# Rotary rows projected once, with their halves swapped by transfers, and head 0's projections moved into the layer norm's turns

**Trace summary.** The page is one execution under the profiler, slowest core; times in us unless marked ns, Lnnn a source line. Parts: engine busy times, 40 slices in busy tenths (PEclk is TensorE's granted clock), DMA queues, the critical chain, the costliest instruction groups (busy, mean ns, idle before and its releaser), DMA issues.

```text
span 2504.4 us, 40095 instructions; the slowest of 8 cores (2489.5 to 2504.4 us)
## 1 busy us (share of the span) xinstructions
PE 2231.8 (89%) x12347; PEld 1819.4 (73%) x12347; DVE 1337.0 (53%) x2521; ACT 925.9 (37%) x1611; POOL 477.5 (19%) x780
## 2 busy tenths in 40 slices
PE   6999999998889899999988998889989899898893
PEld 5755554467778787788887787777878788787772
DVE  5567777848886442465324444434444344444465
ACT  5478777847776354432111111111111111111155
POOL 0000000004441000001122222222222222222245
PEclk9999999999988999998899999999999999999997
DMA  8100001010102232116799999999999999999998
GB/s 243 30 26 13 13 18 38 1 41 27 42 26 77 85 102 86 51 76 219 223 338 336 338 336 337 339 336 333 336 334 338 338 337 338 328 339 334 338 329 293
DMA packets 105846, 508.12 MB, mean 203 GB/s; under 512 B 15573, under 2 KB 16618, under 8 KB 71274
## 3 DMA queue, kind: packets, MB, share of 16 engines
q0 software_dynamic: 90432, 461.78, 57.9%
q1 hardware_dynamic: 15210, 43.76, 5.4%
HBM read 484.51 MB, written 26.21 MB: 204 GB/s over the span
## 4 chain that ended last, share of the span: by engine, by line
PE 63%; DMA 15%; DVE 10%; issue 6%; ACT 4%; POOL 1%; DVEq 1%; ACTq 0%; SPq 0%; POOLq 0%
PE psum L1807 14%; DMA SR<-w_gate_up 11%; PE psum L1834 7%; PE psum L517 6%; PE psum L397 6%; PE psum L1206 5%; PE psum L1820 4%; PE psum L504 4%; DVE acc L1959 3%; PE psum L1776 3%; PE psum L488 2%; PE psum L243 1%; DMA RB<-w_gate_up 1%; PE psum L1792 1%; PE psum L852 1%
## 5 line engine op out<-in xcount | busy, mean ns | idle before, releaser
L1807 PE MATMUL psum<-RB,SR 128*128 128x256 f32 x3264 | 450.3, 293 | 44.4 <-DMA SR<-w_gate_up 43.7
L1807 PEld LDWEIGHTS psum<-RB,SR 128*128 128x128 f32 x3264 | 427.7, 199 | 72.4 <-issue 64.9
L1942 DVE TENSOR_TENSOR RB<-sgt,psum 128x256 fp32r<-128x256 f32 x256 | 107.7, 421 | 623.6 <-ACT sgt L1882 612.4
L1882 ACT ACTIVATE sgt<-psum 128x256 f32<-128x256 f32 x256 | 98.0, 383 | 851.3 <-PE psum L1807 851.3
L1959 DVE TENSOR_TENSOR acc<-acc,psum 128x512 f32<-128x512 f32 x448 | 286.4, 680 | 0.5 <-PE psum L1834 0.5
L604 ACT ACTIVATE SR<-psum 128x1024 fp32r<-128x1024 f32 x256 | 256.9, 1026 | 66.7 <-PE psum L504 59.0
L1834 PE MATMUL psum<-RB 128*128 128x512 f32 x960 | 270.5, 403 | 12.5 <-DVE RB L1949 9.9
L1743 POOL DMA_DIRECT2D SR<-w_down x204 | 108.8, 533 | 714.0 <-PE psum L1820 681.8
L397 PE MATMUL psum<-RA,SR 128*128 128x512 f32 x896 | 230.1, 405 | 3.5 <-DVEq L150 1.8
L1820 PE MATMUL psum<-SR,RB 128*128 128x512 f32 x816 | 221.4, 394 | 0.7 <-DVE RB L1942 0.7
L642 DVE TENSOR_TENSOR zacc<-zacc,SR 128x1024 f32<-128x1024 f32 x160 | 195.9, 1224 | 26.4 <-ACT SR L604 15.6
(11 more groups left out here) (322 smaller groups left out, 3383.3 us busy)
## 6 DMA issues: line engine op xcount, KB each, us to landing
SR<-w_gate_up POOLq DMA_DIRECT2D x204, 1024.0 KB, 16.9
SR<-w_down POOLq DMA_DIRECT2D x204, 512.0 KB, 14.4
RB<-w_gate_up POOLq DMA_DIRECT2D x52, 1024.0 KB, 17.0
RB<-w_down POOLq DMA_DIRECT2D x52, 512.0 KB, 14.4
x<-x SPq DMA_DIRECT2D x16, 512.0 KB, 6.7
SR<-w_hg POOLq DMA_DIRECT2D x16, 512.0 KB, 4.1
kvw<-w_kv POOLq DMA_DIRECT2D x16, 512.0 KB, 3.5
h<-wos SPq DMA_DIRECT2D x16, 512.0 KB, 2.6
```

Of the source, the lines that this page charges most:

```text
L1807: ins = pe.matmul(ps[4 + f % 2][:, h * 256:(h + 1) * 256], wgu_b[i][:, h, j, :], xs3[ex % 2][:, j, :], start=j == 0, stop=j == 7)
```

**Starting point.**

- time, median of 3 runs: 2510.5 us (2507.95 to 2517.57)
- the profiled execution's own time: 2505.99 us
- its span, slowest core: 2504.4 us (all cores 2489.5 to 2504.4)
- TensorE busy over the span: 2231.8 us (89%)
- VectorE, ScalarE busy: 1337.0 us (53%), 925.9 us (37%)
- 60 to 80 us: TensorE, VectorE, ScalarE busy: 16.85, 16.64, 12.12 us of 20
- 100 to 110 us: the same: 10.00, 4.56, 0.00 us of 10
- 120 to 130 us: the same: 7.62, 1.36, 4.61 us of 10
- granted clock, 60 to 120, 120 to 130, 130 to 140 us: 1.00, 0.93, 0.90
- DMA share, 0 to 20, 20 to 40, 40 to 60, 60 to 80 us: 0.88, 1.05, 0.62, 0.16

**Reference program.**

```python
def apply_partial_rope(t, cos, sin):
    rot, rest = t[..., :ROPE_DIM], t[..., ROPE_DIM:]      # ROPE_DIM = 16
    r1, r2 = rot[..., :ROPE_DIM // 2], rot[..., ROPE_DIM // 2:]
    return jnp.concatenate([r1 * c - r2 * s, r2 * c + r1 * s, rest], axis=-1)

h = layer_norm(x, emb_ln_g, emb_ln_b)            # (B, 2048, 1024)
u = jnp.einsum('bld,dc->blc', h, w_in[l])         # ..., dq, dk, dv: 512 columns each
q = apply_partial_rope(q, cos, sin) * (DA_QK_DIM ** -0.5)
k = apply_partial_rope(k, cos, sin)
s = jnp.einsum('bgqd,bgkd->bgqk', q_blk, k)      # 4 heads x 2 components
p = softmax(s); a = p[:, :, 0] - lam * p[:, :, 1]
```

**Modification.** The rotary columns of q and k are ordered so that all first halves lie in rows 0 to 63 and all second halves in rows 64 to 127, and they are projected once. VectorE multiplies the one result by sine (into rtmp) and by cosine; GpSimd's queue copies the two halves of rtmp crosswise into rsw; VectorE adds rsw two turns later. The turns that held the swapped projection now hold head 0's projections, in banks 2 and 3. SyncE's transfers follow each block and are twice as many, as a component's 16 rows now lie in two pieces. The weights of head 1's q are issued behind the eighth projection instead of the fifth.

```diff
             pool.wait_ge(s_x[1], 16)
             pool.dma_start(out=Rb(8192, 4096), in_=w_dv_d).then_inc(s_dvw, 16)
             pool.wait_ge(s_x[4], 16)
-            for i in range(4):
+            for i in range(2):
                 pool.dma_start(out=Rb(4096 + i * 1024, 1024), in_=w_rot_d[i]).then_inc(s_rotw, 16)
...
             pool.wait_ge(s_x[0], 32)
+            qk_w_pool(pool, 1)
             qk_w_pool(pool, 0)
-            qk_w_pool(pool, 1)
+            for r in range(8):
+                pool.wait_ge(s_rope, rope_mults(r))
+                for o in (0, 64):
+                    pool.dma_start(out=rsw[r % 2][64 - o:128 - o, :], in_=rtmp[r % 2][o:o + 64, :]).then_inc(s_rsw[r % 2], 16)
 
... 
-        def rot_pe(pe, i):
-            r, x = divmod(i, 2)
+        def rope_mults(r):
+            return 6 * (r // 2) + 2 * (r % 2) + 2
+
+        def rope_adds(r):
+            return 6 * (r // 2) + r % 2 + 5
+
+        def rot_pe(pe, r):
             tb, w = divmod(r, 2)
-            if i == 0:
-                pe.wait_ge(s_rotw, 64)
+            if r == 0:
+                pe.wait_ge(s_rotw, 32)
                 pe.wait_ge(s_prv, 3)
             if r >= 2:
-                pe.wait_ge(s_rope, 3 * (r - 2) + 2)
+                pe.wait_ge(s_rope, rope_mults(r - 2))
             pe.wait_ge(s_l0e, 8 * (tb + 1))
-            projB(pe, wrot[2 * w + x], tb, 2 * (r % 2) + x).then_inc(s_rpj, 1)
+            projB(pe, wrot[w], tb, w).then_inc(s_rpj, 1)
 
         def ln0_pe(pe):
             pe.wait_ge(s_const, 16)
@@ -277,10 +286,14 @@
                         ins = pe.matmul(ps[4 + c % 2], hT[:, j, c * 128:(c + 1) * 128], wdv[:, j, :], start=j == 0, stop=j == 7)
                     ins.then_inc(s_vpj, 1)
                 if t >= 6:
-                    rot_pe(pe, t - 6)
+                    tb, p = divmod(t - 6, 4)
+                    if p < 2:
+                        rot_pe(pe, 2 * tb + p)
+                    else:
+                        first_proj_pe(pe, 2 * tb + p - 2)
 
         def ln0_act(act):
-            for t in range(20):
+            for t in range(24):
                 if t < 16:
                     rstd_act(act, t, s_lnv, s_lnr)
                 if 2 <= t < 18:
@@ -294,16 +307,18 @@
                 if t < 16:
                     xb = x0[t % NX]
                     xhat_act(act, t, xb[:, 0:512], xb[:, 512:1024], xb, s_lnn, s_lnx)
-                if t >= 4 and t % 2 == 0:
+                if 4 <= t < 20 and t % 2 == 0:
                     act.wait_ge(s_vpj, t - 3)
                     act.copy(VTM[:, t - 4, :], ps[4]).then_inc(s_vsa, 1)
                 if t == 16:
                     prm_act(act)
+                if t >= 9 and (t - 9) % 4 < 2:
+                    first_proj_act(act, 2 * ((t - 9) // 4) + (t - 9) % 4)
 
         def ln0_dve(dve):
             dve.memset(epsc, 128.0 * RMS_EPS)
             dve.memset(nla, -math.log(ALPHA))
-            for t in range(24):
+            for t in range(23):
                 if t < 16:
                     xb = x0[t % NX]
                     dve.wait_ge(s_x[t % NX], 16 * (t // NX + 1))
@@ -325,10 +340,14 @@
                 if 5 <= t < 20 and t % 2:
                     dve.wait_ge(s_vpj, t - 3)
                     dve.tensor_copy(VTM[:, t - 4, :], ps[5]).then_inc(s_vsv, 1)
-                if t >= 8 and t % 2 == 0:
-                    if t % 4 == 0:
-                        dve.wait_ge(s_rtab, 8 * t - 32)
-                    rope_dve(dve, (t - 8) // 2)
+                if t >= 7:
+                    tb, p = divmod(t - 7, 4)
+                    if p == 0:
+                        dve.wait_ge(s_rtab, 32 * (tb + 1))
+                    if p < 2:
+                        rope_mult_dve(dve, 2 * tb + p)
+                    else:
+                        rope_add_dve(dve, 2 * tb + p - 2)
                 if t == 16:
                     prm_dve(dve)
 
@@ -406,20 +425,22 @@
-        wrot = [Rb(4096 + i * 1024, 1024).rearrange("p (j c) -> p j c", c=128) for i in range(4)]
+        wrot = [Rb(4096 + i * 1024, 1024).rearrange("p (j c) -> p j c", c=128) for i in range(2)]
...
         rtmp = [zacc_t[:, 0:512], zacc_t[:, 512:1024]]
+        rsw = [oab_t[:, 0:512], oab_t[:, 512:1024]]
         zacc, oab, zr = zacc_t[:, :], oab_t[:, :], zr_t[:, :]
         oa, ob = oab[:, 0:512], oab[:, 512:1024]
...
-        s_rotw, s_dvw = sem("rot_w_loaded"), sem("dv_w_loaded")
+        s_rotw, s_dvw = sem("rot_w_loaded_or_odd_turned"), sem("dv_w_loaded_or_even_turned")
+        s_rsw, RSW0 = (s_dvw, s_rotw), (16, 32)
...
@@ -433,7 +454,7 @@
 
         def qk_w_pool(pool, i):
             if i >= 2:
-                pool.wait_ge(s_pj, (5, 8)[i - 2] if i < 4 else 4 * (i - 1))
+                pool.wait_ge(s_pj, 8 if i < 4 else 4 * (i - 1))
             pool.dma_start(out=qkw_t[:, (i % 2) * 1024:(i % 2 + 1) * 1024], in_=w_qk_d[i]).then_inc(s_qkw[i % 2], 16)
 
         def da_pool(pool):
@@ -447,22 +468,25 @@
                 slice_pool(pool, n)
 
         def da_sp(sp):
-            sp.wait_ge(s_rope, 24)
             for m, (w, tb) in enumerate(HEAD0):
                 sp.wait_ge(s_pjs, m + 1)
+                sp.wait_ge(s_rope, rope_adds(2 * tb + w))
                 if m:
-                    sp.wait_ge(s_rot, 32 * m)
+                    sp.wait_ge(s_rot, 64 * m)
                 cs = slice(tb * 512, (tb + 1) * 512)
                 for c in range(2):
-                    sp.dma_start(out=qkT[0][w][64 * c:64 * c + 16, cs].bitcast(F32), in_=rot[w][16 * c:16 * c + 16, cs].bitcast(F32)).then_inc(s_rot, 16)
+                    for f in range(2):
+                        sp.dma_start(out=qkT[0][w][64 * c + 8 * f:64 * c + 8 * f + 8, cs].bitcast(F32), in_=rot[w][64 * f + 8 * c:64 * f + 8 * c + 8, cs].bitcast(F32)).then_inc(s_rot, 16)
+            sp.wait_ge(s_rot, 512)
             for hh in range(1, 4):
                 for w in range(2):
                     sp.wait_ge(s_pjs, 8 * hh + 4 * w + 4)
                     for c in range(2):
-                        r0 = 32 * hh + 16 * c
-                        sp.dma_start(out=qkT[hh % 2][w][64 * c:64 * c + 16, :].bitcast(F32), in_=rot[w][r0:r0 + 16, :].bitcast(F32)).then_inc(s_rot, 16)
-
-        HEAD0 = ((1, 0), (0, 0), (0, 1), (0, 2), (0, 3), (1, 1), (1, 2), (1, 3))
+                        for f in range(2):
+                            r0 = 64 * f + 16 * hh + 8 * c
+                            sp.dma_start(out=qkT[hh % 2][w][64 * c + 8 * f:64 * c + 8 * f + 8, :].bitcast(F32), in_=rot[w][r0:r0 + 8, :].bitcast(F32)).then_inc(s_rot, 16)
+
+        HEAD0 = ((1, 0), (0, 0), (1, 1), (0, 1), (1, 2), (0, 2), (1, 3), (0, 3))
 
         def first_proj_pe(pe, m):
             w, tb = HEAD0[m]
@@ -470,12 +494,13 @@
                 pe.wait_ge(s_qkw[w], 16)
             if m >= 2:
                 pe.wait_ge(s_pjs, m - 1)
-            projB(pe, qkw[w], tb, m % 2).then_inc(s_pj, 1)
+            projB(pe, qkw[w], tb, 2 + m % 2).then_inc(s_pj, 1)
 
         def first_proj_act(act, m):
             w, tb = HEAD0[m]
             act.wait_ge(s_pj, m + 1)
-            act.copy(qkT[0][w][:, tb * 512:(tb + 1) * 512], ps[m % 2]).then_inc(s_pjs, 1)
+            act.wait_ge(s_rope, rope_mults(2 * tb + 1))
+            act.copy(qkT[0][w][:, tb * 512:(tb + 1) * 512], ps[2 + m % 2]).then_inc(s_pjs, 1)
 
         def proj_pe(pe, hh, b, js):
             i = 2 * hh + b // 4
@@ -494,9 +519,11 @@
             hh, qb = divmod(g, 4)
             q, k = qkT[hh % 2]
             if n in (0, 4, 8, 12):
-                pe.wait_ge(s_rot, (64, 192, 224, 256)[n // 4])
+                pe.wait_ge(s_rot, (128, 192, 320, 448)[n // 4])
+            if n == 48:
+                pe.wait_ge(s_rot, 512)
             if n % 64 == 0 and n:
-                pe.wait_ge(s_rot, 256 + 64 * hh)
+                pe.wait_ge(s_rot, 512 + 128 * hh)
             if n >= 2:
                 pe.wait_ge(s_de, n - 1)
             for c in range(2):
@@ -538,16 +565,13 @@
             pe.matmul(ps[7], onesR, osq, start=True, stop=True).then_inc(s_dss, 1)
 
         def da_pe(pe):
-            pe.wait_ge(s_rope, 20)
-            for m in range(8):
-                first_proj_pe(pe, m)
+            pe.wait_ge(s_rope, rope_mults(7))
+            scores_pe(pe, 0)
             pe.wait_ge(s_pjs, 8)
-            pe.wait_ge(s_rope, 24)
+            scores_pe(pe, 1)
             pe.wait_ge(s_vsa, 8)
             pe.wait_ge(s_vsv, 8)
             pe.wait_ge(s_zsel, 48)
-            scores_pe(pe, 0)
-            scores_pe(pe, 1)
             for n in range(256):
                 g, kc = divmod(n, 16)
                 hh, l = divmod(n, 64)
@@ -590,9 +614,6 @@
             act.activation(ob, ps[7], AF.Exp, scale=-0.5).then_inc(s_dna, 1)
 
         def da_act(act):
-            act.wait_ge(s_rope, 23)
-            for m in range(8):
-                first_proj_act(act, m)
             for n in range(256):
                 g, kc = divmod(n, 16)
                 hh, l = divmod(n, 64)
@@ -620,15 +641,19 @@
```

(29 more changed lines are left out.)

**Estimate beforehand.** A chain of waits through VectorE, ScalarE and TensorE bounds the turns; behind them, TensorE's projections, then rotary transfers. −14.7, −8.1, +5, +2 make about −16 us; turns −2 and load 2 sooner give about −20: 2491 us, range 2483 to 2501.

**After the run.** Change in run time: -1.1%.

The changed kernel took 2484.4 us in the median of six executions, beside 2509.77 us for the kernel before. In two of the six one die ran at a lower clock, and times compared from here on are of undisturbed executions only: the four others lie between 2481.2 and 2486.4 us, median 2482.1 us. The ratio is 0.9893, 95% interval 0.9878 to 0.9909, which is 27 us less (23 to 31 us). Nine later executions of the kernel before, on the chip of the first four experiments, have the median 2506.3 us; against these the gain is 24 us. On a second chip, where the kernel before took 2526.6 us, the changed one took 2499.0 us (ratio 0.9872, interval 0.9774 to 0.997).

A forecast was written before the change was run, and what follows sets the result against it.

The forecast's parts named there:

- The term for the turns: Layer norm's turns: VectorE's waits for TensorE carry two operations instead of three, half the turns carry none; −2 us.
- the new wait: Start of attention: head 1's weights, issued behind the last projection, land about 2 us after their first use wants them; +2 us.
- The projections and the rotary transfers behind the turns: Behind the turns: head 0's projections go, −14.7 us; transfers follow each block, so most of the 8.1 us waiting goes.
- The start of attention: Up to the fifth pair of score matmuls: 8.1 us of waiting goes, 5 us of first scores, exponential and products stays.
- The load: Load-bound start: rotary weights half as large, so the fifth tile's successor comes some 2 us sooner.
- The other side: Turns: GpSimd-queue swaps, or VectorE waiting two turns running, lengthen each of 16 turns by 1.5 us; ends at 2515 us.

The follow-up runs named there:

- the first four experiments: Changed kernel with rotary weights loaded twice, 2484.1 us; one more VectorE wait, 2483.9 us; head 1's projection three steps later, 2479.0 us; rotary transfers held back, 2495.9 us.

**Why the prediction was right in direction and too small.**

Forecast were 2491 us and a range of 2483 to 2501 us. The kernel took 2482.1 us, about 1 us below its lower end. The kernel gained 27 us (23 to 31 us) where 20 us were forecast. Two steps of the forecast failed. The term for the turns was sized at 2 us and measured 5.0 us. And the price of the new wait left out the clock: TensorE at half clock behind it cost the median core 3 us and the slowest ones 9 us.

*The main cause.* The gain comes from eight projections fewer and from head 0's remaining eight standing where they cost little. With the rotary rows projected once but head 0's projections left behind the turns, the eleven turns from the fifth to the sixteenth V projection took 47.9 us instead of 55.2 us, and the first score came 23.1 us behind the last V projection instead of 25.1 us: 9.3 us in all. Moving the projections into the turns lengthened those turns to 50.2 us and brought the first score to 9.2 us: 11.6 us more, of which 2.6 us are two waits that stood only in the arrangement without the move. Together this is 20.9 us. The last score of attention comes 21.2 us earlier, as the other stretches nearly cancel: 2.8 us less before the fifth V projection, 2.9 us more in attention. The turns could take the projections because they were limited by VectorE and the waits around it: from 42 to 80 us it is busy 33.8 of 38 us whether they stand in the turns or not, while TensorE rises from 30.35 to 36.48 us. Its waits for evictions in these turns fall from 9.4 to 1.5 us. The arrangement without the move was traced on a second chip, and the change has the same stretches, 50.2 and 9.2 us, on both chips.

*The projections and the rotary transfers behind the turns.* Forecast: 14.7 us of projections go, and the scores stop waiting for transfers. The way from the last V projection to the first score became 15.9 us shorter, 14.5 us by eight projections and 1.35 us by the wait for transfers. With the transfers held back until the last rotary sum, the first score came 11.1 us later and the kernel took 2495.9 us, so their overlap was as necessary as was said.

*The start of attention and the new wait.* Forecast: the 8.1 us from the last projection to the fifth pair of scores are waiting for rotary rows, of which 5 us are necessary work, and a new wait of 2 us comes, 7 us instead of 8.1 us. The 8.1 us were read wrongly: TensorE waited 1.35 and 0.34 us for these transfers, and the rest is work, waits for ScalarE and, from 128.7 us on, half clock. Measured on the slowest core after the change: 9.5 us, with a wait of 2.7 us for head 1's weights (1.7 to 3.3 us by core). The wait was seen, its price was not: the clock stood in no term of the forecast. Behind the wait the granted clock fell to 0.50 on all eight cores, for 3.4 to 23.9 us; before the change it had fallen there for 3.4 to 10.2 us. With head 1's projection three steps later the wait was gone, and every core stayed at 1.00 there; the way from the first to the last pair of scores fell from 385.6 to 394.0 us, by core, to 384.0 to 385.2 us, although a shorter wait had come up at the next head. This step was missing altogether, and it works against the change: 3 us on the median core, 9 us on cores 0 and 4, which ended last. The Trainium skill, TensorE: Matmul & The Clock Gate, section HAM oscillation, tells of a loop whose waits for transfers put the array back to the slow clock each time. Here 0.50 followed a wait of 2.7 us for a transfer and again one of 1.4 us; but the four stands of 1.6 us in the turns before the change left the clock at 1.00, so not every stand of that length does it.

*The turns.* Forecast: 2 us, from two operations behind VectorE's wait instead of three and from fewer waits. Measured: 5.0 us. This is the term of the sum that was mis-sized. It was estimated without a row for what the turns would be limited by. TensorE has eleven projections beside V's in these eleven turns before and after, so the gain is none of its work. The old round of two turns, 10.8 us, was a loop through three engines in which TensorE was idle 12% of the time: four stands of 1.6 us for ScalarE's evictions, 6.3 us in all. After the change two stands of 0.8 us are left, 1.5 us. Of the 5.0 us the missing waits of VectorE make 1.2 us: with them alone put back, the turns took 51.4 us.

*The load.* Forecast: 2 us. Measured: 0.9 and 2.8 us in the two traces of the change; with the 1 MB loaded again the start took 21.3 us, as before. This held.

*What stayed open.* Up to the last score the errors nearly cancel, 3.0 us in the turns against the start of attention, and 20 us forecast stand beside 21.2 us measured. So the mis-sized turns don't explain the whole distance from 20 to 27 us; the rest lies behind the last score or in the spread of the slowest core. The median core took 2474.8 to 2477.2 us in four executions of the changed kernel and 2495.8 to 2502.2 us in nine of the kernel before, about 23 us apart, little more than the 21.2 us. The expert stage runs the same instructions; on the median core it took 1254.9 us from its first matmul to its last before the change and 1250.8 to 1253.5 us in five traces of changed kernels on the first chip, while the cores of one trace differ by up to 14 us. In the trace before, two cores had a granted clock of 0.81 for 149 us of it. Nothing there points to the change. That the three operations behind the wait make up the other 3.8 us of the turns is argued only.

*The other side*, turns longer by the swaps through GpSimd's queue, was forecast with 1.5 us for each of 16 turns. In the first trace of the change it did not come: VectorE's additions find their half two turns later without a wait, except the last two, where VectorE waits 1.8 and 1.1 us off the path. It did come on single cores elsewhere. On 18 of the 56 cores in the seven traces of kernels with the swaps, VectorE waited 0.5 to 4.5 us for a half before the sixteenth V projection. Where it waited more than 1 us, the turns took 50.7 to 54.6 us instead of the 50.2 us that most cores have, and 55.1 us instead of 47.9 us in the kernel without head 0's projections there. Each of these waits stands at the first block of positions, at 50 to 62 us, behind a swap that needed 7 us or more from issue to landing, where the other cores' needed at most 7.3 us. So the swaps have room enough on most cores and too little on some.

**What to carry to other kernels.**

Before moving work, ask which engine sets the loop that takes it in: a matmul group of 1.8 us cost 0.4 us in turns that VectorE limited (2.3 us for six) and its full time behind them. When a late load is shifted behind a removed stretch, price the wait twice, once for itself and once for the clock that it takes TensorE down to; consumers that can start a few steps later are the cheapest remedy, if the last of them doesn't run into the next deadline. And compare stretches between fixed instructions core by core: lengths that agree to 0.1 us on eight cores decide what times with a spread of 5 us can't. Take the length that most cores share, and look for the wait on a core that differs: one took 54.6 us for the same turns, as a transfer landed 3 us too late for VectorE.

**What the runs showed of the hardware.**

The length of the low-clock stretch doesn't follow from the length of the wait. In one execution of one program a wait of 1.7 us (core 4) was followed by 23.9 us at half clock, one of 3.3 us (core 3) by 6.8 us and one of 2.7 us (core 0) by 20.5 us, though TensorE was busy without a break from 110 us on. With the transfers held back, a low stretch of 17.1 us on core 0 began already within a wait of 10.9 us. In the profile such a stretch looks like full use: 5.00 of 5.00 us busy, with 11 to 13 matmuls instead of 20 to 22.

Transfers of one size took very different times in one stage. The swaps are 64 rows of 512 numbers each, 128 KB. With head 1's projection later (core 0) they took 5.4 to 10.0 us from issue to landing at 44 to 49 us, with a DMA share of 0.80 from 42 to 52 us, and 2.2 to 2.5 us from 87 us on, with 0.27 from 85 to 95 us.
